# A two-layer network on one core: where masks, norms, zeroing and loads of its recurrence stages are made, and how phases end

### Which function is being tuned?

```python
def rwkv7_time_mix(r, w_lo, k, v, a_lo, w0, w2, a0, a2, k_k, k_a, r_k, ln_g):
    w_log = -jax.nn.softplus(-(w0 + jnp.tanh(w_lo) @ w2)) - 0.5
    decay = jnp.exp(-jnp.exp(w_log))
    a = jax.nn.sigmoid(a0 + a_lo @ a2)
    kk = to_heads(k * k_k)
    kk = kk / jnp.maximum(jnp.linalg.norm(kk, axis=-1, keepdims=True), 1e-12)
    k = k * (1 + (a - 1) * k_a)
    def step(state, inp):
        r_t, w_t, k_t, v_t, kk_t, a_t = inp
        sa = jnp.einsum("bhvk,bhk->bhv", state, -kk_t)
        state = (state * w_t[:, :, None, :] + sa[..., None] * (kk_t * a_t)[:, :, None, :]
                 + v_t[..., None] * k_t[:, :, None, :])
        return state, jnp.einsum("bhvk,bhk->bhv", state, r_t)
    ...

def memory_attention(q, mem_n, w_kv, q_g, k_g):
    ...
    s = jnp.einsum("bthd,bmhd->bhtm", q, k).astype(jnp.float32) * HEAD_DIM ** -0.5
    p = jax.nn.softmax(s, axis=-1).astype(v.dtype)
    return jnp.einsum("bhtm,bmhd->bthd", p, v).reshape(bsz, seq, GROUP_W)
```

### What was edited?

It does seven things. (1) The semaphores of a phase are cleared by runs of neighbouring numbers. (2) An attention's loads go on three semaphores, awaited before the tops, the scores and the values of a head; forgetting attention issues the loads for its tops first. (3) mLSTM's gain is loaded later and on its own semaphore. (4) The sums of squares of RWKV's keys, and the power -0.5 of them, are made in the heads phase. (5) The recurrence's masks are made at the start of the mem phase. (6) The solved cells are moved by ScalarE's queue, no longer by SyncE's, which also stores the attention's outputs. (7) The recurrence's tiles are zeroed by VectorE and ScalarE, with a semaphore per use.

```diff
     def close(self):
-        for s in self.sems:
-            self.nc.sync.sem_clear(s)
+        numbers = sorted(s.num for s in self.sems)
+        firsts = [n for n in numbers if n - 1 not in numbers]
+        lasts = [n for n in numbers if n + 1 not in numbers]
+        for first, last in zip(firsts, lasts):
+            self.nc.sync.sem_clear(range(first, last + 1))
         self.nc.all_engine_barrier()
...
-        def enter(h):
-            if h not in seen:
-                pe.wait_ge(head_in[h % 2], 16 * n_loads * (h // 2 + 1))
-                seen.append(h)
+        def await_loads(arrived, n, h):
+            if (n, h) not in seen:
+                pe.wait_ge(arrived[h % 2], 16 * loads[n] * (h // 2 + 1))
+                seen.append((n, h))
...
+            act.dma_start(self.diagonal[b * CELL:(b + 1) * CELL], cells_of(d["rwkv_X"])[b]).then_inc(self.x_in, 16)
+        act.wait_ge(self.x_in, 16 * CELLS)
...
+        for n in range(NB):
+            yield TURN * NT - LEAD + AFTER + 2 * n
+            if n == 0:
+                pe.wait_ge(h_in, NT)
+            factors.sum_squares(pe, n, p_sums)
...
+    def sum_squares(self, pe, n, out):
+
+        if n == 0:
+            pe.wait_ge(self.sel_ready, 1)
+        pe.wait_ge(self.sq_ready, n + 1)
+        for c in range(NT):
+            to = (n * NT + c) * 2
+            last = self.nc.tensor.matmul(out[:, to:to + 2], self.sq[n][:, c * P:(c + 1) * P], self.head_sel[:], start=True, stop=True)
+        last.then_inc(self.sums_ready, 1)
...
+            yield 2 * T
+            pool.wait_ge(self.clamped, 1)
+            nc.gpsimd.tensor_tensor(self.norm[:].rearrange("p n c h -> p (n c h)"), self.norm_sq[:].rearrange("p n c h -> p (n c h)"),
+                                    g.neg_half[:].to_broadcast([P, NB * NT * 2]), ALU.pow)
...
-            for c in range(of.start, of.stop):
-                to = (n * NT + c) * 2
-                last = nc.tensor.matmul(p_sums[:, to:to + 2], sq[n][:, c * P:(c + 1) * P], head_sel[:], start=True, stop=True)
-        last.then_inc(sums_ready, 1)
-        pe.wait_ge(clamped, 1)
...
-        act.wait_ge(clamped, 1)
-        nc.scalar.activation(norm[:], norm[:], ACT.Sqrt).then_inc(root_ready, 1)
...
+            def zero(ap, done):
+                blocks = ap.rearrange("p (n t) -> p n t", t=P)
+                nc.scalar.activation(blocks, g.ident[:].unsqueeze(1).to_broadcast([P, blocks.shape[1], P]), ACT.Copy, scale=0.0)
+                act.drain().then_inc(done, 1)
...
-            nc.vector.transpose(cells_T[:].rearrange("p g j -> p (g j)"), cells.diagonal[:].rearrange("p g j -> p (g j)"))\
-                .then_inc(turned, 1)
-            for b in range(AHEAD):
-                nc.vector.memset(prod[b][:], 0.0)
-            for ap in (*state, xl5, xl6):
-                nc.vector.memset(ap[:], 0.0)
-            dve.drain().then_inc(zeroed, 1)
-            dve.wait_ge(const_in, 16)
-
-            nc.vector.tensor_scalar(gain[:], gain[:], HD ** 0.5, None, ALU.mult)
-            dve.wait_ge(masks_ready, 1)
+            nc.vector.memset(prod[0][:], 0.0)
+            nc.vector.transpose(cells_T[:].rearrange("p g j -> p (g j)"), cells.diagonal[:].rearrange("p g j -> p (g j)"))
+            dve.drain().then_inc(turned, 1)
```

More of the change, by code:

```diff
@@ L1158, in _, with attention @@
             interleave(*(stage[4](dve) for stage in stages))
-def attention(nc, d, g, ph, plan, kT, v, n_loads, load_head, query_rows, key_rows, key_tops, y_dst, tri=None, key_bias=None, tables=None, fills=(),
+def attention(nc, d, g, ph, plan, kT, v, loads, load_head, query_rows, key_rows, key_tops, y_dst, tri=None, key_bias=None, tables=None, fills=(),
               s_bufs=3, m_bufs=2, o_bufs=2, m_banks=1, sums=None):
@@ L1188, in attention @@
     ones_ready, const_ready = sem("ones_ready"), sem("const_ready")
-    head_in = [sem(f"head{b}_in") for b in range(2)]
+    tops_in, scores_in, values_in = ([sem(f"{n}{b}_in") for b in range(2)] for n in ("tops", "scores", "values"))
     unit_ready, unit_done, neg_ready, diag_ready = sem("unit_ready"), sem("unit_done"), sem("neg_ready"), sem("diag_ready")
@@ L1205, in load @@
                 sp.wait_ge(o_ready, plan.ends[plan.group(h - 2, GROUPS - 1)])
-            load_head(sp, h, b, q1[b], q2[b], head_in[b])
+            load_head(sp, h, b, q1[b], q2[b], tops_in[b], scores_in[b], values_in[b])
             if tables:
@@ L1296, in unit @@
             h, q, u, pieces, masked = plan.units[plan.items[i][1]]
-            enter(h)
+            await_loads(tops_in, 0, h)
             out = p_m[i % m_bufs]
@@ L1317, in scores @@
             n, cols, out = plan.group(h, q), slice(q * BANK + lo, q * BANK + hi), p_s[s % s_bufs]
+            await_loads(scores_in, 1, h)
             if first:
@@ L1342, in values @@
             n = plan.group(h, q)
+            await_loads(values_in, 2, h)
             if first and n >= o_bufs:
@@ L1521, in units_of, with load_head @@
                 yield q * GROUP + j, [(0, c, min(BANK, end - c))], c + BANK >= end
-    def load_head(sp, h, b, q1, q2, head_in):
+    def load_head(sp, h, b, q1, q2, tops_in, scores_in, values_in):
         if h == 0:
             key_bias.load(sp, d["fox_a"])
+        sp.dma_start(raw(kx[b][0:HD, :]), d["qkmT"][0, GW + h * HD:GW + (h + 1) * HD, :]).then_inc(tops_in, 16)
+        sp.dma_start(raw(kx[b][HD:HD + 2, :]), d["fox_rows"][h]).then_inc(tops_in, 16)
+        sp.dma_start(raw(qx[b][0:HD, :]), d["qkmT"][0, h * HD:(h + 1) * HD, :]).then_inc(tops_in, 16)
         for part in range(2):
             sp.dma_start(raw(kT[b][part * HD:(part + 1) * HD, :]), d["qkmT"][part, GW + h * HD:GW + (h + 1) * HD, :])\
-                .then_inc(head_in, 16)
+                .then_inc(scores_in, 16)
             for q, half in ((q1, 0), (q2, 1)):
[L1530 to L1533, removed]
+                sp.dma_start(raw(q[part * HD:(part + 1) * HD, :]), d["qkmT"][half, h * HD:(h + 1) * HD, :]).then_inc(scores_in, 16)
         sp.dma_start(v[b][:, :, b * HD:(b + 1) * HD], d["fox_v"].rearrange("(n p) c -> p n c", p=P)[:, :, h * HD:(h + 1) * HD])\
-            .then_inc(head_in, 16)
-    return attention(nc, d, g, ph, Plan(GH, blocks_of, lambda q: list(units_of(q))), kT, v, 10, load_head, lambda b, q1: qx[b],
+            .then_inc(values_in, 16)
+    return attention(nc, d, g, ph, Plan(GH, blocks_of, lambda q: list(units_of(q))), kT, v, (3, 6, 1), load_head, lambda b, q1: qx[b],
                      lambda b: kx[b], None, d["y1T"][0:GW], tri=(tri_q, tri_k, ident), key_bias=key_bias,
@@ L1543, in mem_attention, with load_head @@
     kT, v = [ph.sb(f"kT{b}", [P, NMEM], F32R) for b in range(2)], [ph.sb(f"v{b}", [P, NMEM // P, P]) for b in range(2)]
-    def load_head(sp, h, b, q1, q2, head_in):
+    def load_head(sp, h, b, q1, q2, tops_in, scores_in, values_in):
         for part in range(2):
-            sp.dma_start(raw(kT[b][part * HD:(part + 1) * HD, :]), d["mem_kT"][part, h * HD:(h + 1) * HD, :]).then_inc(head_in, 16)
-            for q, half in ((q1, 0), (q2, 1)):
+            sp.dma_start(raw(kT[b][part * HD:(part + 1) * HD, :]), d["mem_kT"][part, h * HD:(h + 1) * HD, :]).then_inc(tops_in, 16)
+        for q, half, arrived in ((q1, 0, tops_in), (q2, 1, scores_in)):
+            for part in range(2):
                 sp.dma_start(raw(q[part * HD:(part + 1) * HD, :]), d["qkmT"][half, 2 * GW + h * HD:2 * GW + (h + 1) * HD, :])\
-                    .then_inc(head_in, 16)
+                    .then_inc(arrived, 16)
         sp.dma_start(v[b][:, :, b * HD:(b + 1) * HD], d["mem_v"].rearrange("(n p) c -> p n c", p=P)[:, :, h * HD:(h + 1) * HD])\
-            .then_inc(head_in, 16)
+            .then_inc(values_in, 16)
     plan = Plan(GH, lambda q: [(b, 0, BANK) for b in range(NMEM // P)],
                 lambda q: [(q * GROUP + j, [(0, 0, NMEM)], False) for j in range(GROUP)])
-    return attention(nc, d, g, ph, plan, kT, v, 7, load_head, lambda b, q1: q1, lambda b: kT[b], None, d["y1T"][GW:2 * GW], s_bufs=2)
+    return attention(nc, d, g, ph, plan, kT, v, (4, 2, 1), load_head, lambda b, q1: q1, lambda b: kT[b], None, d["y1T"][GW:2 * GW], s_bufs=2)
 D2 = 512
@@ L2531, in units_of, with load_head @@
                 yield u, [(0, T, NMEM)], False
-    def load_head(sp, h, b, q1, q2, head_in):
+    def load_head(sp, h, b, q1, q2, tops_in, scores_in, values_in):
         for part in range(2):
             at = slice(part * HD, (part + 1) * HD)
[L2536 to L2541, removed]
+            sp.dma_start(raw(kT[b][at, 0:T]), d["qk2T"][part, D2 + h * HD:D2 + (h + 1) * HD, :]).then_inc(tops_in, 16)
+            sp.dma_start(raw(kT[b][at, T:TK2]), d["ctx_kT"][part, h * HD:(h + 1) * HD, :]).then_inc(tops_in, 16)
+            sp.dma_start(raw(q1[at, :]), d["qk2T"][0, h * HD:(h + 1) * HD, :]).then_inc(tops_in, 16)
+        sp.dma_start(raw(q2[0:HD, :]), d["qk2T"][1, h * HD:(h + 1) * HD, :]).then_inc(scores_in, 16)
```

(128 more changed lines are left out.)

4 lines of the change are left out of this document (1 added, 3 removed).

### What does the profiler show before the change?

The page is one execution under the profiler, slowest core; times in us unless marked ns, Lnnn a source line. Parts: engine busy times, 40 slices in busy tenths (PEclk is TensorE's granted clock), DMA queues, the critical chain, the costliest instruction groups (busy, mean ns, idle before and its releaser), DMA issues. The chain is left out here.

```text
span 3736.2 us, 40044 instructions
## 1 busy us (share of the span) xinstructions
PE 3256.7 (87%) x14595; PEld 2496.7 (67%) x14595; DVE 1464.2 (39%) x2536; ACT 881.1 (24%) x1433; POOL 786.3 (21%) x843
## 2 busy tenths in 40 slices
PE   4949999899996988865699499799999895999799
PEld 2727888688885666543499388677888633666587
DVE  0023333313312667567544022277200122777533
ACT  1022221211011333342122133332001101544400
POOL 2043222211111212144333322111111001000121
PEclk7679999899997999966699699899999997999899
DMA  5333232412226134033100466522222217666364
GB/s 171 115 124 108 86 102 85 166 67 72 72 75 145 46 78 111 19 97 82 34 10 12 133 185 186 176 79 112 83 86 78 91 40 156 129 152 140 84 193 146
DMA packets 312454, 385.39 MB, mean 103 GB/s; under 512 B 86407, under 2 KB 244216, under 8 KB 297720
## 3 DMA queue, kind: packets, MB, share of 16 engines
q1 hardware_dynamic: 296276, 379.33, 35.5%
q10 hardware_dynamic: 16016, 3.95, 0.6%
HBM read 247.56 MB, written 135.66 MB: 103 GB/s over the span
## 5 line engine op out<-in xcount | busy, mean ns | idle before, releaser
L611 PE MATMUL f_psum_out<-f_x_high,f_w_high 128*128 128x512 f32 x1440 | 567.5, 394 | 33.3 <-DVE f_x_low L594 24.2
L611 PE MATMUL f_psum_out<-f_x_low,f_w_high 128*128 128x512 f32 x1440 | 563.2, 391 | 0.0
L611 PE MATMUL f_psum_out<-f_x_high,f_w_low 128*128 128x512 f32 x1440 | 562.8, 391 | 0.0
L611 PEld LDWEIGHTS f_psum_out<-f_x_high,f_w_high 128*128 128x128 f32 x1440 | 272.1, 189 | 94.0 <-issue 19.4
L611 PEld LDWEIGHTS f_psum_out<-f_x_low,f_w_high 128*128 128x128 f32 x1440 | 272.2, 189 | 57.4 <-issue 1.7
L611 PEld LDWEIGHTS f_psum_out<-f_x_high,f_w_low 128*128 128x128 f32 x1440 | 272.0, 189 | 57.2
L1346 PE MATMUL nbr_psum_o<-nbr_probT,nbr_v 128*128 128x512 f32 (+3 forms) x576 | 236.4, 491 | 0.3 <-ACT nbr_probT L1397 0.3
L481 PE MATMUL p_psum_proj<-p_w_high,p_h_high 128*128 128x512 f32 x512 | 208.3, 407 | 19.4 <-POOL p_w_low L296 10.5
L602 POOL CAST f_w_high<-f_w 128x1024 fp32r<-128x1024 f32 x45 | 46.7, 1039 | 768.3 <-PE f_psum_out L611 552.3
L481 PE MATMUL p_psum_proj<-p_w_low,p_h_high 128*128 128x512 f32 x512 | 202.5, 395 | 0.0
L481 PE MATMUL p_psum_proj<-p_w_high,p_h_low 128*128 128x512 f32 x512 | 202.1, 395 | 0.0
(11 more groups left out here) (547 smaller groups left out, 6220.5 us busy)
## 6 DMA issues: line engine op xcount, KB each, us to landing
f_w<-in_w_fm SPq DMA_DIRECT2D x45, 512.0 KB, 5.8
ada_w<-in_w_ada SPq DMA_DIRECT2D x6, 2048.0 KB, 17.6
scratch_qkmT<-p_qkT_out SPq DMA_DIRECT2D x32, 384.0 KB, 4.7
scratch_z1T<-f_out SPq DMA_DIRECT2D x10, 1024.0 KB, 4.8
p_z<-scratch_z1T SPq DMA_DIRECT2D x16, 640.0 KB, 5.8
p_xt<-in_x SPq DMA_DIRECT2D x16, 512.0 KB, 3.9
p_staging<-in_w_tok SPq DMA_DIRECT2D x8, 1024.0 KB, 5.7
scratch_hT<-p_h_slot SPq DMA_DIRECT2D x16, 512.0 KB
```

Source lines behind the costliest of these rows:

```text
L611: last = nc.tensor.matmul(self.p_out[b][:, at], self.w_parts[b][w_part][:, k, :], self.x_parts[x_part][:, k, at], start=(k == 0 and i == 0 ...
```

### What were the times without the change?

| what | before |
|---|---|
| median of 3 runs (lowest to highest) | 3731.46 us (3725.37 to 3754.88) |
| profiled execution, its own time | 3737.91 us |
| its span | 3736.2 us |
| mean granted TensorE clock | 0.914 |
| TensorE busy | 3256.7 us (87%) |
| VectorE, ScalarE, GpSimd busy | 39%, 24%, 21% |

### What did the forecast say?

Barriers fence the phases, so savings at their starts or ends count if the phase's chain moves too; projections filling TensorE stay untouched. 5 - 2 + 5 + 6 + 9 = 23 us, taken as 20: 3711 us, between 3693 and 3729.

### Faster or slower?

Run time went down by 1.3%.

| what | before | after |
|---|---|---|
| median, first series | 3731.09 us | 3689.7 us (3685.5 to 3696.18, 4 runs) |
| median, beside the experiments | 3740.41 us | 3702.8 us (3684.16 to 3717.95, 6 runs) |
| profiled execution, its own time; span | 3737.91; 3736.2 us | 3691.31; 3688.3 us |
| mean granted TensorE clock | 0.914 | 0.92 |

The ratio of after to before is 0.9871 (95% interval 0.9842 to 0.9899) in the first series and 0.9893 (0.9859 to 0.9928) in the second. The medians fell by 41.4 and 37.6 us, where 20 were forecast; the ratios stand for 48 and 40 us.

A forecast was written before the change was run, and what follows sets the result against it.

The forecast's parts named there:

- Clears: Phase ends: 2 us of the 5.5 us before the next phase estimated as clears; 9 us gained over a dozen phases.
- Heads start: Start of the heads phase: three loads for the tops start TensorE about 9 us earlier, scores wait for six more; 5 us.
- Norms made in the heads phase: Mem phase start gains 10 us, sums in TensorE's queue at the heads phase's end lose 12: 2 us lost on balance.
- End of the mem phase: Mem phase end: with two queues the outputs' stores overlap the moves of the solved cells; 5 us gained.
- Recurrence start: Before the recurrence's first masking, 10.7 us after the start: one zeroing and the transpose remain, some 4.5 us; 6 us gained.
- Absorption: Parts of a shift are usually absorbed, as memory attention shares VectorE with the elimination: 20 us taken from 23.

### Why was the prediction wrong?

The forecast was 3711 us, between 3693 and 3729; the changed kernel took 3689.7 us, 41 less than the kernel before, and 3702.8 in a second series, 38 less than the kernel before beside it. The main cause of the gain is that semaphores are cleared by runs: alone, in the kernel before, this took the time from 3736.79 to 3703.97 us (ratio 0.9915, 0.9885 to 0.9944), and with it undone the changed kernel took 3725.58 us, 0.9971 of the kernel before.

Point by point, the forecast against what was measured:

- **Clears, 9 us: this step failed, by its size.** It took 2 us for the clears at the end of the mem phase and 9 us for a dozen phases, counted as having fewer semaphores. The trace of the kernel before has 435 clears: 47 at that end, which took 3.0 us, and 23 to 53 at all ends but the first. Clears by runs alone removed 402 instructions (40044 to 39642 on the page), and made the stages before and after the middle of the kernel 9.0 and 9.8 us shorter and the three ends between them 2.0 to 2.2 each: 25 us, or 0.06 us a clear. Undoing them in the changed kernel costs 27 us in the same stages. The 2 us of gain at one end were right; the step from one end to all of them was not. Both the number of clears and their time stood in the trace of the kernel before.
- **Heads start, 5 us, from loads awaited in three parts.** The first attention unit comes 9.1 us earlier in its phase (31.6 to 22.5 us), the first scores 6.0 us, for they wait for more loads: right as to the waits. What the whole phase gains by it was not measured apart. In the neighbourhood phase nothing was gained (28.2 and 28.0 us), as forecast.
- **Norms made in the heads phase: 10 us gained in the mem phase, 12 lost in the heads phase.** In the mem phase TensorE's first use of the norms comes 9 us earlier, 14.7 us after the phase's start instead of 23.8. In the heads phase the sums of the keys' squares take 7.2 to 7.7 us of TensorE, and with 30 of their 32 matmuls left out the phase was 7.4 to 7.7 us shorter than in three executions with nearly the same clock. The forecast priced them by 1.5 to 1.86 us for an eighth, read in the mem phase, where the granted clock was 0.50 (1589.1 to 1609.6 us); in the heads phase it was mostly 1.00. So by these two figures the move was a gain of 1 to 2 us, not the loss of 2 us that was forecast.
- **End of the mem phase, 5 us, from moving the solved cells by a second queue.** With the cells back on SyncE's queue it was 2.6 us longer: half of the forecast, since the moves' landing still ends the phase (ScalarE's wait for them ended at 1803.82 us, SyncE's for the stores at 1802.84). The Trainium skill, DMA: Bandwidth & Descriptors, section Issuing engines are not separate DMA queues, says that issuing from several engines saves only the issuing time. The trace agrees: 2.6 us were saved, and the issue of the four loads, which no longer holds the stores back, takes 4.9 us.
- **Recurrence start, 6 us, from sharing the zeroing.** The first masking comes 6.0 us earlier, and VectorE's zeroing put back made it 5.6 us later: right as to the start. The whole stage varied by 25 us with the clock (219.4 to 244.8 us in five profiles with the shared zeroing).
- **Absorption, 3 us off the sum.** Hardly any is seen where it can be read. The mem stage is 13.0 us shorter with the clears one by one in both kernels (222.0 against 235.0), and 14.1 to 14.5 us shorter with clears by runs in both, where 15 were forecast. The recurrence was 6.1 us shorter (231.9 against 238.0) and the heads stage 5.7 us longer, where 6 and a loss of 7 were forecast, but these two stages vary by as much from execution to execution of one code.

The parts add up to 25 to 27 us of clears and about 13 of the rest, 38 to 40 us, near the 41 and 38 us of the medians and the 40 of the second ratio; the first ratio says 48. The first profile is 47.9 us shorter than that of the kernel before; its recurrence of 219.4 us, 12.5 us below two other executions with the same zeroing, more than covers what is beyond the 40. That is the clock of that execution: a second profile of the same program took 244.7 us there. The range was drawn around the small sum, and neither its width nor its place allowed for a term that was three times too small.

In the first profile of the changed kernel the granted clock fell to 0.50 for some 6 us behind the first group of sums. The sums alone do not bring that about: in the second profile, with the same sums, it was 1.00 from 1561 to 1580 us. What did is not known.

### What carries over to other kernels?

Where phases are fenced by barriers, count what the fence itself does, at every fence: instructions on the queue that opens it are on the path, however cheap each is (here 49 clears fewer took 2.2 us off one end). A term that repeats should be priced from its number of repetitions in the program, not from one place and a guess at the others. And before a gain inside a stage is credited to a change, the stage's granted clock is to be read in two executions of the same program.

### What did the runs show of the hardware?

A clear of a semaphore by SyncE costs about 0.06 us: at the end of the heads phase 52 clears started 0.055 us apart and took 2.8 us. A clear of a run took little more: three of them took 0.26 us at the same place, 0.03 to 0.12 us each, and the gap from the phase's last store to the next phase fell from 5.79 to 3.59 us.

TensorE's granted clock stayed at its lower level, 1.2 GHz, for very different times at the same place: in the recurrence it reached 2.4 GHz about 9 us after the phase's start in one execution of the changed kernel and about 64 us after it in another, where TensorE had been busy 31.5 and 32.0 us of two stretches of 32 us. The stage took 219.4 and 244.7 us, so 55 us at the lower level cost 25 us. The Trainium skill, TensorE: Matmul & The Clock Gate, section What's actually happening, says that the throttled state is the default, that activity releases it and that the point of release varies by some 500 ns from run to run. The trace agrees that it varies, but not in how much: here it was 9 and 64 us, and the measurement decides.

A power on GpSimd took 10.52 us for 64 values in each of 128 partitions, and 1.01 us for 4.
